# A transformer-like block on eight cores: block products in sevens instead of eights, and activations kept channel-major

### What does this kernel compute?

```python
h   = rmsnorm(x, norm1_g)
b_a, c_a, v_a, v_b, g_a, g_b = split(h @ w_in)        # widths 1024 x 4, 2048 x 2
u   = causal_depthwise_conv(c_a * v_a, conv_w, conv_b) # 3 taps
y_a = (b_a * u) @ w_a_out
p   = trailing_mean(v_b, windows 2, 4, 8, 16) - v_b    # 4 groups of 256 channels
y_b = per_group_linear(p, w_pool) * pool_scale
x   = x + (sigmoid(g_a + bias_a) * y_a + sigmoid(g_b + bias_b) * y_b) @ w_o
h2  = rmsnorm(x, norm2_g)
x   = x + (silu(h2 @ w_ffn_gate) * (h2 @ w_ffn_up)) @ w_ffn_down   # inner width 5632
out = rmsnorm(x, final_g)
```

### Which lines change?

The two halves of 512 tokens, and pairs of output blocks and of channel halves, form two-by-two block matrices. For them seven products are taken in place of eight (`PSPEC`): five of the seven use a sum or difference of weight blocks (`ASPEC`, made per unit of weights) and five one of activation blocks (`BSPEC`, made once per activation), and the four results are put together from three PSUM banks (`common`, `c11`, `c22`). This holds for all units of 128x4096 weights but the first six of the input projection, the first four of the feed-forward part, and the down projections of the first and the last chunk; the feed-forward part has chunks of 4, 8, 8, 8, 8 and 8 blocks. The mixers' two smaller projections (`w_a_out`, `w_pool`) stay plain. x comes in and goes out channel-major (turned on the host), so there are no transposes; the norms' sums over channels are matmuls with a matrix of ones, and the first units multiply x before its norm is known and scale the result. The core of the diff (`stt` is VectorE's scalar_tensor_tensor, `tt` its tensor_tensor, `acopy` and `func` ScalarE, `dl_mm` and `dl_post` the last chunk's matmuls and its add to x with a square):

```diff
-G = 4
-FG = NF // G
...
+CHUNKS = (4, 8, 8, 8, 8, 8)
...
+    units += [("gate", j) for j in range(16)]
+    units += [("wo", j) for j in range(8)]
+    units += [("ff", 0, f) for f in range(CHUNKS[0])]
+    for c in range(NCH):
+        if c + 1 < NCH:
+            units.append(("ff", c + 1, 0))
+        units += [("dn" if c + 1 < NCH else "dl", c, u) for u in range(8 // dn_groups(c))]
+        if c + 1 < NCH:
+            units += [("ff", c + 1, f) for f in range(1, CHUNKS[c + 1])]
+    return units
+
...
+    def quad(m1, c1, m2, c2):
+        a = m1[:, c1 * 128:(c1 + 1) * 128]
+        b = m2[:, c2 * 128:(c2 + 1) * 128]
+        return np.concatenate([kv(a[:1024]), kv(a[1024:]), kv(b[:1024]), kv(b[1024:])], axis=1)
...
+            ASPEC = [("s5", "11", "12", ALU.add), ("s1", "11", "22", ALU.add), ("s2", "21", "22", ALU.add),
+                     ("s7", "12", "22", ALU.subtract), ("s6", "21", "11", ALU.subtract)]
+            BSPEC = [("s4", "21", "11", ALU.subtract), ("s1", "11", "22", ALU.add), ("s6", "11", "12", ALU.add),
+                     ("s3", "12", "22", ALU.subtract), ("s7", "21", "22", ALU.add)]
...
+                q, rq = quadv(n), rawq(n)
+                place = n >= 16
...
+                pcs = take(3 if place else 5)
+                ops = {"11": (q["11"], rq["11"]), "22": (q["22"], rq["22"])}
+                for i, (name, a, c, op) in enumerate(ASPEC):
+                    if place and i >= 3:
+                        t = {"s7": "12", "s6": "21"}[name]
+                        dst, rd = q[t], rq[t]
+                    else:
+                        dst, rd = ba(pcs[i], 1024).rearrange("p (k c) -> p k c", k=8), r_pc[pcs[i]]
+                    ops[name] = (dst, rd)
+                    queue.append(lambda dst=dst, rd=rd, a=a, c=c, op=op: tt(dst, q[a], q[c], op, [rq[a], rq[c]], [rd]))
+                wsum[n] = ops
...
+            PSPEC = [(0, "s5", "22", True), (1, "22", "s4", True), (2, "s1", "s1", True), (0, "11", "s3", False),
+                     (1, "s2", "11", False), (2, "s7", "s7", False), (0, "s6", "s6", False)]
+
+            def products(n, k0, nk, banks, mv, mr):
+                ops = wsum[n]
+                out = []
+                for (bi, wn, bn, st) in PSPEC:
+                    w, rw = ops[wn]
+
+                    def go(B=banks[bi], w=w, rw=rw, bn=bn, st=st):
+                        mmg(bank(B), lambda k: w[:, k0 + k, :], lambda k: mv(bn, k), nk, st, [rw] + mr(bn), [r_bank[B]])
+                    out.append(go)
+                return out
+
+            def run_group(prods, urg, carry, left=0, extra=None):
+                for s in range(7):
+                    prods[s]()
+                    if extra and s in extra:
+                        extra[s]()
+                    for c in (carry if s == 0 else urg[s - 1]):
+                        c()
+                    pump(-(-len(queue) // (7 - s + 7 * left)))
+                return urg[6]
+
+            gctr = {"n": 0}
...
+            def common(par, bk):
+                X, Y, Z = bk
+                return {
+                    0: [lambda: acopy(tS[par], bank(X), [r_bank[X]], [r_tS[par]])],
+                    1: [lambda: tt(tD[par], bank(Y), tS[par], ALU.subtract, [r_bank[Y], r_tS[par]], [r_tD[par]])],
+                    2: [lambda: tt(tS[par], bank(Z), tD[par], ALU.add, [r_bank[Z], r_tD[par]], [r_tS[par]])],
+                    3: [],
+                    4: [lambda: tt(tS[par], tS[par], bank(Y), ALU.subtract, [r_tS[par], r_bank[Y]], [r_tS[par]])],
+                    5: [], 6: [],
+                }
+
+            def c11(par, Z, dst=None, rdst=None):
+                dst, rdst = (tD[par], r_tD[par]) if dst is None else (dst, rdst)
+                return lambda: tt(dst, bank(Z), tD[par], ALU.add, [r_bank[Z], r_tD[par]], [rdst])
+
+            def c22(par, X, dst=None, rdst=None):
+                dst, rdst = (tS[par], r_tS[par]) if dst is None else (dst, rdst)
+                return lambda: tt(dst, bank(X), tS[par], ALU.add, [r_bank[X], r_tS[par]], [rdst])
...
+            for b in range(NB):
+                xs_bf(0, b, "dve")
+                sq(0, b, sqr[b % 5], r_sqr[b % 5])
+                ones_mm(bank(6), sqr[b % 5], b == 0, b == NB - 1, [r_sqr[b % 5]], [r_bank[6]])
+                if b % 4 == 3 and b < 12:
+                    warm(5)
+            rfac(S1, r_S1, 0, 6)
+            halo_mm(0, 5)
+            pl_mm(0, (0, 1), *smv(0))
+            halo_mm(1, 5, 32)
+            pl_mm(1, (2, 3), *smv(0))
...
+            def residual(par, bk, j):
+                X, Y, Z = bk
+                urg = common(par, bk)
+                urg[2].append(addx(0, j, tD[par], [r_tD[par]], "pool"))
+                urg[3].append(addx(1, j, bank(X), [r_bank[X]]))
+                urg[4].append(addx(0, j + 8, bank(Y), [r_bank[Y]]))
+                urg[4].append(addx(1, j + 8, tS[par], [r_tS[par]], "pool"))
+                urg[5].append(addx(0, j, bank(Z), [r_bank[Z]]))
+                urg[6].append(addx(1, j + 8, bank(X), [r_bank[X]]))
+                return urg
...
+            def act_sums(slot, odd):
+                for i in ((0, 1, 3, 4) if odd else (2,)):
+                    name, a, c, op = BSPEC[i]
+                    ra = r_act[slot]
+                    tt(actv(slot, name), actv(slot, a), actv(slot, c), op, [ra[a], ra[c]], [ra[name]])
...
+                if u[0] == "ff":
+                    f = u[2]
+                    slot = slot_of(pair0[c] + f // 2)
+                    odd = f % 2 == 1
+                    par, bk = parity()
+                    X, Y, Z = bk
+                    prods = products(n, 0, 8, bk, nv, nr)
+                    urg = common(par, bk)
+                    o1, o2 = ("21", "22") if odd else ("11", "12")
+                    ra = r_act[slot]
+                    urg[3].append(lambda X=X, par=par: func(tE[par], bank(X), AF.Silu, [r_bank[X]], [r_tE[par]]))
+                    urg[5].append(c11(par, Z))
+                    urg[5].append(lambda par=par: func(tD[par], tD[par], AF.Silu, [r_tD[par]], [r_tD[par]]))
+                    urg[6].append(c22(par, X))
+                    urg[6].append(lambda par=par, Y=Y, d=actv(slot, o1), r=ra[o1]: tt(
+                        d, bank(Y), tD[par], ALU.mult, [r_bank[Y], r_tD[par]], [r]))
+                    urg[6].append(lambda par=par, d=actv(slot, o2), r=ra[o2]: tt(
+                        d, tE[par], tS[par], ALU.mult, [r_tE[par], r_tS[par]], [r]))
+                    if c != last_c:
+                        urg[6].append(lambda slot=slot, odd=odd: act_sums(slot, odd))
+                    carry = run_group(prods, urg, carry)
+                    issue()
+                    continue
...
+                ng, n2 = dn_groups(c), CHUNKS[c] // 2
+                slots = [slot_of(pair0[c] + k) for k in range(n2)]
+                for g in range(ng):
+                    j = u[2] * ng + g
+                    par, bk = parity()
+                    prods = products(n, g * n2, n2, bk, lambda bn, k: actv(slots[k], bn),
+                                     lambda bn: [r_act[s][bn] for s in slots])
+                    urg = residual(par, bk, j)
+                    carry = run_group(prods, urg, carry, left=ng - 1 - g)
+                issue()
...
+            for b in range(NB):
+                B = rot[b]
+                dl_mm(0, b, B, 6 if b < 5 else 0, 8)
+                lasti = dl_post(0, b, B)
+            for b in range(NB):
+                B = rot[NB + b]
+                dl_mm(1, b, B, 0, 8)
+                if b == 1:
+                    fin_rstd(0, lasti)
+                i1 = dl_post(1, b, B)
+                if b >= 2:
+                    final(0, b - 2, "pool" if b % 4 == 1 else "dve")
+            final(0, NB - 2, "dve")
+            fin_rstd(1, i1)
+            final(0, NB - 1, "pool")
+            for b in range(NB):
+                final(1, b, "pool" if b % 3 == 2 else "dve")
```

More of the change, by code:

```diff
@@ L1 @@
 from contextlib import ExitStack
+from collections import deque
 import numpy as np
@@ L15 @@
 D = 2048
-KD = 16
 T = 1024
@@ L19, with dn_groups, unit_plan, job_plan @@
 TT = T + H
-NTOK = T // 128
 DI = 8192
+NB = 16
 NF = 44
-G = 4
-FG = NF // G
-SLOT = 6144
-NSLOT = 4
 EPS = 1e-6
 POOL_W = (2, 4, 8, 16)
-JOB_SIZES = ([6144] * 8 + [6144, 6144, 4096] + [5376] * 16 + [4096] * 8
-             + ([4096] * FG + [FG * 512] * 4) * G)
-WTOTAL = sum(JOB_SIZES)
+CHUNKS = (4, 8, 8, 8, 8, 8)
+F0 = [sum(CHUNKS[:c]) for c in range(len(CHUNKS))]
+NCH = len(CHUNKS)
+KB = 256
+NPL = 4
+XH = NB * H
+XT = NB * 512
+def dn_groups(c):
+    return 16 // CHUNKS[c]
+def unit_plan():
+    units = []
+    for i in range(4):
+        units += [("cv", 2 * i), ("cv", 2 * i + 1), ("vb", i), ("b", i)]
+    units += [("gate", j) for j in range(16)]
[8 more added lines that the diff above has]
+    return units
+UNITS = unit_plan()
+def job_plan():
+    jobs = [(u, 4096) for u in UNITS[:16]]
+    for j in range(16):
```

(270 more changed lines are left out.)

1171 lines of the change are left out of this document (602 added, 569 removed).

### Where does the old version spend its time?

The page is one execution under the profiler, slowest core; times in us unless marked ns, Lnnn a source line. Parts: engine busy times, 40 slices in busy tenths (PEclk is TensorE's granted clock), DMA queues, the critical chain, the costliest instruction groups (busy, mean ns, idle before and its releaser), DMA issues.

```text
span 1608.6 us, 19498 instructions; the slowest of 8 cores (1606.4 to 1608.6 us)
## 1 busy us (share of the span) xinstructions
PE 1567.9 (97%) x7655; PEld 725.1 (45%) x7805; DVE 396.1 (25%) x527; ACT 211.5 (13%) x330; POOL 51.8 (3%) x102
## 2 busy tenths in 40 slices
PE   5999999999999999999999999999999999999997
PEld 2444444444444444544444444444444444444443
DVE  4422236222222212621012211022111022110126
ACT  5311112111111100510000000000000000000004
POOL 0000000000000000000000000000000000000000
PEclk8999999999999999999999999999999999999999
DMA  9863325444454385374464344453444543444615
GB/s 264 157 119 66 67 49 85 81 76 69 71 84 79 53 239 102 53 131 78 73 102 73 56 79 74 84 92 53 79 79 73 94 83 53 79 77 73 103 24 209
DMA packets 18215, 146.14 MB, mean 91 GB/s; under 512 B 2160, under 2 KB 2240, under 8 KB 2624
## 3 DMA queue, kind: packets, MB, share of 16 engines
q0 software_dynamic: 13968, 116.40, 43.1%
q1 hardware_dynamic: 4160, 28.49, 5.1%
HBM read 252.89 MB, written 8.39 MB: 162 GB/s over the span
## 4 chain that ended last, share of the span: by engine, by line
PE 96%; DMA 2%; issue 1%; DVE 1%; ACT 1%; SPq 0%; POOL 0%; DVEq 0%; ACTq 0%; POOLq 0%
PE ps L409 95%; DMA wring<-wpack 1%; DMA arenaC<-x_c 1%; PE ps L394 1%; ACT arenaC L368 0%; DVE arenaC L383 0%; DVE arenaB L724 0%; ACT arenaA L399 0%; DVE arenaB L402 0%; DVE arenaA L402 0%; ACT L373 0%; SPq L418 0%; DVE arenaA L753 0%; DVE arenaA L665 0%; ACT arenaC L614 0%
## 5 line engine op out<-in xcount | busy, mean ns | idle before, releaser
L409 PE MATMUL ps<-arenaB,wring 128*128 128x512 bf16 x2759 | 605.6, 379 | 4.5 <-DVE arenaB L402 1.5
L409 PE MATMUL ps<-arenaA,wring 128*128 128x512 bf16 (+1 forms) x2700 | 520.7, 351 | 8.2 <-DMA wring<-wpack 4.5
L409 PEld LDWEIGHTS ps<-arenaB,wring 128*128 128x128 bf16 x2816 | 275.3, 98 | 333.5 <-issue 1.6
L409 PEld LDWEIGHTS ps<-arenaA,wring 128*128 128x128 bf16 x2752 | 241.6, 98 | 286.7 <-issue 9.2
L409 PE MATMUL ps<-wring,arenaC 128*128 128x512 bf16 x1380 | 303.1, 379 | 1.5
L409 PEld LDWEIGHTS ps<-wring,arenaC 128*128 128x128 bf16 x1408 | 137.7, 98 | 166.2
L696 DVE TENSOR_TENSOR arenaC<-ps,arenaC 128x512 bf16<-128x512 f32 x88 | 60.9, 692 | 541.5 <-PE ps L409 539.7
L694 ACT ACTIVATE arenaC<-ps 128x512 f32<-128x512 f32 x88 | 52.5, 597 | 772.9 <-PE ps L409 772.9
L753 DVE TENSOR_TENSOR arenaA<-ps,arenaA 128x512 f32<-128x512 f32 x128 | 88.5, 691 | 200.3 <-PE ps L409 193.5
L409 PE MATMUL ps<-wring,arenaB 128*128 128x512 bf16 x501 | 110.4, 379 | 0.6
L309 POOL DMA_DIRECT2D wring<-wpack x94 | 49.6, 529 | 1430.6 <-PE ps L409 1430.6
(11 more groups left out here) (48 smaller groups left out, 243.0 us busy)
## 6 DMA issues: line engine op xcount, KB each, us to landing
wring<-wpack POOLq DMA_DIRECT2D x53, 1024.0 KB, 9.6
wring<-wpack POOLq DMA_DIRECT2D x16, 1408.0 KB, 12.1
wring<-wpack POOLq DMA_DIRECT2D x16, 1344.0 KB, 11.9
wring<-wpack POOLq DMA_DIRECT2D x9, 1536.0 KB, 13.9
arenaA<-x_c SPq DMA_DIRECT2D x10, 1024.0 KB, 25.8
out<-arenaB SPq DMA_DIRECT2D x8, 1024.0 KB, 3.9
arenaB<-x_c SPq DMA_DIRECT2D x4, 1024.0 KB, 23.2
arenaC<-norm_g SPq DMA_DIRECT2D x2, 1024.0 KB, 13.4
```

The lines of the kernel that those rows point to most:

```text
L409: ins = e.matmul(out_ap, lhs_fn(k), rhs_fn(k), start=(k == 0), stop=(k == nk - 1))
```

### How fast was the old version?

| What | Value |
|---|---|
| time, median of 3 runs | 1610.11 us (1609.85 to 1610.63) |
| span of the profiled execution, slowest core | 1608.6 us |
| spans of the eight cores in it | 1606.4 to 1608.6 us |
| busy: TensorE matmul, VectorE, ScalarE, GpSimd | 97%, 25%, 13%, 3% of the span |
| chain that ended last | TensorE 96%, transfers 2%, VectorE 1%, ScalarE 1% |
| read from HBM, written | 252.89 MB, 8.39 MB |

### What happened to the run time?

| What | Before | After |
|---|---|---|
| time, median | 1610.19 us | 1508.27 us |
| span of the profiled execution | 1608.6 us | 1506.5 us |
| VectorE, GpSimd busy | 25%, 3% | 71%, 18% |

A forecast was written before the change was run, and what follows sets the result against it. TensorE was taken as the bound. From 1610 us: 155 less for matmuls, 25 more for down projections, 15 handovers, 10 end, 10 less for transposes, giving 1495; 10 for waits on weights made 1505 us, range 1465 to 1565.

The forecast's parts named there:

- The main cause: All chains of matmuls on TensorE: 7104 matmuls become 6384, 720 fewer at 0.216 us each, 155 us less.
- The second half of the feed-forward part: Down projections: VectorE's adds and sums, 4.9 + 1.6 us, exceed 6.0 us of matmuls; 0.8 us lost a group, 25 us.
- The feed-forward's first half: Feed-forward units: VectorE's about 9 us a unit stays hidden under 12.1 us of matmuls.
- The end: Behind the last matmul: half of the output, 4 MB, is scaled and stored there, about 10 us longer.
- Handovers: At the start, the output projection and both norms: about 15 us more than before.
- transposes gone: At the start and between the norms: transposes that go give 10 us or so.
- waits on weights: Allowance for waiting on weights, no place given: 10 us added, from 1495 to 1505 us.
- The rival: 16-bit sums at 32-bit rate, groups wait for PSUM adds: some 106 groups lose 2 us each, about 1650 us; slower 0.06.

### Why was the prediction right?

The kernel was forecast at 1505 us (1465 to 1565) and took 1508.27, against 1610.19 before. The main term and its cause were right; that the smaller terms came out within a few microseconds together was partly luck, as two of them had other causes than the forecast gave.

**The main cause, 720 fewer matmuls at 0.216 us each, 155 us: right.** In the profile after, 448 matmuls of unbroken units take 96.71 us, 0.2159 us each. With the seven products put back to eight, and all else of the new layout kept, the kernel took 1623.8 us: the products are the whole gain, 115.5 us, and the layout by itself loses 12.7 us against the kernel before. Of the 155.5 us, 101.9 arrived; the rest went to three places.

**The second half of the feed-forward part (the down projections), where VectorE has more to do than TensorE, forecast as 25 us: near in size (22.3), right in that VectorE's load stalls TensorE, but the size is partly luck.** The stretch with these down units takes 687.09 us for 3080 matmuls; at the pace of the kernel with eight products, 759.73 us for 3520, it would take 664.8, so 22.3 us are lost. With the sums of weight blocks left out it took 665.25 us. But with the sums kept and only GpSimd's additions left out it took 674.61: 12.5 of the 22.3 us hang on these additions, which the forecast put at nothing. They made VectorE's sums longer (776 ns in place of 683) and made it wait for them. The two gains, 21.8 us without the weight sums and 12.5 without the additions, overlap, for what GpSimd slows are these sums. The forecast reached its 25 us the other way, by counting VectorE's work too high: it added up whole durations, 0.69 us for each of seven adds, where such instructions start 0.60 us apart. By the windows VectorE is busy for 12.25 us per unit of two groups, and for 11.75 without GpSimd's additions, against 12.1 us of TensorE; the forecast had 13.0 against 12.1, and another 0.6 for gaps. A sum of 1024 bf16 columns was put at the rate of a 16-bit copy of 2048, 0.61 us; it takes 0.68 where GpSimd adds nothing, 0.60 of it before the next may start.

**The feed-forward's first half, forecast as hidden: right.** Eight units run as one piece of 448 matmuls in 96.71 us.

**The end, forecast as 10 us longer: right in kind, too small.** From the last down matmul to the end it takes 25.5 us against 10.4, so 15.1 more. The forecast counted the scaling and the stores of half the output, but not the 8 us of the chain ahead of them: squares that GpSimd adds one after the other (3.4 us), the sum over channels (2.5 us), the logarithm and exponential (2 us with a copy). Without the norm of that half the kernel took 1489.95 us, and 5.9 us lay behind the last matmul.

**Handovers (15 us more), transposes gone (10 us less), waits on weights (10 us more): the sum of 15 was near, by luck.** 53.6 us were lost again in all (155.5 less 101.9); 22.3 and 15.1 leave 16.2. The kernel with eight products in the new layout has the handovers and no transposes, and besides its longer end it is about 2 us faster than the kernel before (12.7 us slower, of which the end is 15.1): these two terms, forecast as 5 us more together, came to about 2 us less; how each of them came out no run shows. The term that failed is the wait on weights: TensorE has no wait for weights of note in the new kernel's list of waits, and VectorE waited 3.3 us for them in the output projection. In their place come 17.4 us that the seven products lose ahead of the down units, against the kernel with eight: in the mixers and the first gate unit TensorE stood still for 2.88, 2.64 and 5.00 us, each time behind VectorE, which has the sums on top of the mixers' own work. Leaving out the sums of weight blocks gave 10.4 us of the 17.4 back. Part of the loss was the clock: behind the longest of these pauses 2.7 us went to a lower granted clock (below). The rest of the 17.4 us is not taken apart by any run.

**The rival, that sums run at the 32-bit rate and each group loses: refuted.** 1024 bf16 columns take 682 ns where 1039 columns in 32 bits take 1233 ns, and the feed-forward units with seven products run without a break.

### What carries over to other kernels?

One product in eight can be saved by block sums where TensorE is the bound and the sums fit beside it: count VectorE's busy time per group of matmuls in each stage, by a window and not by adding up durations that overlap, and look for the stage where it reaches TensorE's (here 12.25 us against 12.1 per unit, with half the contraction length per group), for what is lost there is lost once per unit. In such a stage count what a second engine does to the first as well: GpSimd's additions cost 12.5 us in the down units, and nothing in the output projection, where VectorE had time to spare. Where these additions had better be made was not tried. And look at what follows the last matmul: a norm over channels at the end holds back every store of its tokens, so a smaller last block of tokens would hold back less (not tried here).

### What did the hardware show?

GpSimd's additions of two SBUF operands nearly double VectorE's: 1258 ns with them, 683 ns without, for the same sum of 1024 bf16 columns in the output projection, while adds from PSUM took 683 ns with them and 690 without. The Trainium skill, page "GPSIMD Engine Reference", section "Key points", says that GpSimd shares its SBUF interfaces with VectorE and that VectorE instructions with two SBUF inputs contend for them; the trace agrees, for these sums have two SBUF inputs and the adds from PSUM have one. It was not the transfers of x: the sums are at 683 ns without GpSimd's additions while x is loaded all the same.

A sum in 16 bits goes through its columns twice as fast as one in 32 bits, but a short one gains less than that: 512 columns take 419 ns, 1024 take 682 and 2048 take 1218, so 0.52 ns a column and some 150 ns that do not depend on the length; 512 columns in 32 bits take 693 and 1039 take 1242 (in the kernel before).

```profile
L397 DVE TENSOR_TENSOR arena<-arena 128x512 bf16<-128x512 bf16 x120 | 45.0, 419 | 3.0 <-DVE arena L397 0.5
...
L397 DVE TENSOR_TENSOR arena<-arena 128x2048 bf16<-128x2048 bf16 x20 | 23.4, 1218 | 0.0
```

A long pause of TensorE can cost more than itself. The windows view of the changed kernel, and its TensorE timeline around its longest pause, at the first gate unit:

```profile
278.80:282.00 3.20, 3.18 (x8) 1.15 (x9) 2.27 (x4) 0.00 (x0) 0.00 (x0) 0.50 0.01 3
286.00:290.00 4.00, 4.00 (x20) 1.78 (x19) 1.89 (x3) 1.93 (x3) 0.53 (x1) 1.00 0.38 45
...
280.00:300.00 20.00, 20.00 (x85) 8.65 (x84) 10.90 (x18) 3.40 (x5) 0.53 (x1) 0.90 0.35 53
300.00:320.00 20.00, 20.00 (x94) 9.05 (x93) 13.65 (x23) 4.81 (x7) 1.58 (x3) 1.00 0.56 79
```

```profile
265.03 8.79 PE L416 MATMUL ps<-arena 128*128 128x512 bf16 x40 [0.50 <-DVE arena L397]
278.82 21.51 PE L416 MATMUL ps<-arena 128*128 128x512 bf16 x87 [5.00 <-DVE arena L397]
```

Behind the 5.00 us without a matmul the granted clock is 0.50 from 278.8 to 282 us, the level of 1.2 GHz, with 8 matmuls in 3.2 us; from 286 us on it is 1.00 again, 2.4 GHz, with 20 in 4 us. Over the 20 us from 280 it averages 0.90: 85 matmuls, in place of 94 in the next 20. The 87 matmuls took 21.51 us where 0.216 us each would be 18.8. Behind the pauses of 2.88 and 2.64 us in the mixers the clock was lower too (0.69 from 141 to 146 us, 0.64 from 221.3 to 226), while over the whole stretch with the down units, whose pauses are 1.1 us at most, it was 1.00.
